# One more block-product chunk pair in the down projections, and a new order around it

**Profile.** How to read it: one execution, slowest core, us unless ns; L and a number is a source line. 1 busy time by engine, 2 the same in 40 slices (tenths; PEclk the granted TensorE clock), 3 DMA queues, 4 the chain that set the end, 5 groups by cost and what they waited for, 6 DMA issues and landing times.

```text
span 1765.6 us, 20086 instructions
## 1 busy us (share of the span) xinstructions
PE 1754.4 (99%) x7996; PEld 1456.2 (82%) x7996; DVE 1448.1 (82%) x1436; ACT 957.7 (54%) x1024; POOL 146.1 (8%) x185
## 2 busy tenths in 40 slices
PE   9999999999999999999999999999999999999998
PEld 7888888888888888888888888888888888888886
DVE  6999999999888777755855558999999999987676
ACT  5655565555555445744443447565555555564543
POOL 0011111111000000260000000111111111000000
PEclk9999999999999999999999999999999999999999
DMA  8566666666566666765544655666666666566664
GB/s 287 181 202 203 202 201 199 199 204 208 179 204 201 202 196 198 217 189 167 156 148 138 206 175 203 199 195 202 204 209 195 203 203 206 187 199 192 206 202 155
DMA packets 155773, 345.36 MB, mean 196 GB/s; under 512 B 10568, under 2 KB 11152, under 8 KB 155296
## 3 DMA queue, kind: packets, MB, share of 16 engines
q1 hardware_dynamic: 154832, 339.79, 61.8%
q0 software_dynamic: 736, 4.26, 0.7%
q10 hardware_dynamic: 112, 0.03, 0.0%
HBM read 341.94 MB, written 2.10 MB: 195 GB/s over the span
## 4 chain that ended last, share of the span: by engine, by line
PE 97%; DMA 1%; DVE 1%; ACT 0%; issue 0%; DVEq 0%; POOLq 0%; POOL 0%; SPq 0%
PE ps L1463 22%; PE ps L1465 22%; PE ps L1464 22%; PE ps L1698 7%; PE ps L1700 7%; PE ps L1699 7%; PE ps L1772 2%; PE ps L1774 2%; PE ps L1775 2%; PE ps L1633 1%; PE ps L1876 1%; DMA raw<-in_ffn_w_down_dram 1%; PE ps L1913 0%; PE ps L1559 0%; PE ps L1482 0%
## 5 line engine op out<-in xcount | busy, mean ns | idle before, releaser
L884 DVE TENSOR_TENSOR wlo<-raw,whi 128x1024 fp32r<-128x1024 f32 x440 | 541.1, 1249 | 167.5 <-ACT whi L486 166.3
L486 ACT ACTIVATE whi<-raw 128x1024 fp32r<-128x1024 f32 x440 | 456.5, 1056 | 277.1 <-DMA raw<-in_ffn_w_down_dram 156.7
L1463 PE MATMUL ps<-whi,xT_hi 128*128 128x512 f32 x1080 | 426.3, 395 | 0.1
L1465 PE MATMUL ps<-whi,xT_lo 128*128 128x512 f32 x1080 | 421.0, 390 | 0.0
L1464 PE MATMUL ps<-wlo,xT_hi 128*128 128x512 f32 x1080 | 420.5, 389 | 0.0
L1463 PE MATMUL ps<-whi,hT_hi 128*128 128x512 f32 x672 | 261.9, 390 | 0.0
L1465 PE MATMUL ps<-whi,hT_lo 128*128 128x512 f32 x672 | 261.5, 389 | 0.0
L1464 PE MATMUL ps<-wlo,hT_hi 128*128 128x512 f32 x672 | 261.4, 389 | 0.0
L1465 PEld LDWEIGHTS ps<-whi,xT_lo 128*128 128x128 f32 x1080 | 202.7, 188 | 42.9
L1463 PEld LDWEIGHTS ps<-whi,xT_hi 128*128 128x128 f32 x1080 | 202.8, 188 | 42.6 <-issue 1.1
L1464 PEld LDWEIGHTS ps<-wlo,xT_hi 128*128 128x128 f32 x1080 | 203.0, 188 | 40.3
(11 more groups left out here) (208 smaller groups left out, 2507.5 us busy)
## 6 DMA issues: line engine op xcount, KB each, us to landing
raw<-in_ffn_w_down_dram SPq DMA_DIRECT2D x136, 512.0 KB, 3.8
raw<-in_ffn_w_gate_dram SPq DMA_DIRECT2D x96, 512.0 KB, 3.8
raw<-in_ffn_w_up_dram SPq DMA_DIRECT2D x96, 512.0 KB, 3.7
raw<-in_w_in_dram SPq DMA_DIRECT2D x80, 512.0 KB, 3.7
srawB<-in_ffn_w_gate_dram SPq DMA_DIRECT2D x40, 512.0 KB, 4.9
srawB<-in_ffn_w_up_dram SPq DMA_DIRECT2D x40, 512.0 KB, 4.9
srawA<-in_ffn_w_gate_dram SPq DMA_DIRECT2D x40, 512.0 KB, 4.6
srawA<-in_ffn_w_up_dram SPq DMA_DIRECT2D x40, 512.0 KB, 4.6
```

The source lines that it names most:

```text
L486: nc.scalar.activation(hi_of(g), raw_of(g), ACT.Copy).then_inc(hi_ready, 1)
L884: V.tensor_tensor(lo_of(g), raw_of(g), hi_of(g).bitcast(f32), ALU.subtract).then_inc(lo_ready, 1)
L1463: mm(bank, a_hi, w_hi, start=start, stop=False, skip_group_check=skip)
L1465: return mm(bank, a_lo, w_hi, start=False, stop=stop, skip_group_check=skip)
```

**Timings so far.**

- time, median of 3 runs: 1766.92 us (1766.6 to 1767.27)
- span of the profiled execution: 1765.6 us
- PE busy: 1754.4 us (99%)
- DVE busy: 1448.1 us (82%)
- ACT busy: 957.7 us (54%)
- mean granted TensorE clock: 0.999 of full speed
- chain that ended last: PE 97%, DMA 1%, DVE 1%
- a group's three sums on DVE: 1226, 692 and 692 ns
- PE idle in 480 to 710 us: 0.7 us, once, for the low part of the first group's sums

**Computes.**

```python
D_MODEL, SEQ, D_FF = 2048, 256, 5632        # BATCH = DEPTH = 1, float32

def swiglu(h, w_gate, w_up, w_down):
    return (jax.nn.silu(h @ w_gate) * (h @ w_up)) @ w_down

def reference(x, ...):
    h = swiglu(rmsnorm(x, ffn1_pre_g), ffn1_w_gate, ffn1_w_up, ffn1_w_down)
    x = x + 0.5 * rmsnorm(h, ffn1_post_g)
    h = rmsnorm(x, mix_pre_g)
    q, f_logit, i, g, u = split(h @ w_in)
    y_rec = hgrn2_mixer(q, f_logit, i, g, ...)     # gated linear recurrence
    y_pool = pool_mixer(u, w_pool, pool_scale)     # causal pooling
    x = x + rmsnorm(concatenate([y_rec, y_pool]) @ w_out, mix_post_g)
    h = swiglu(rmsnorm(x, ffn2_pre_g), ffn2_w_gate, ffn2_w_up, ffn2_w_down)
    return x + 0.5 * rmsnorm(h, ffn2_post_g)
```

**Change tried.** Six chunk pairs in a column pair go by block products instead of five, so 32 plain chunks are left instead of 34. The groups stand four plain chunks apart instead of five. In the first column pair the two chunks joined to the last group's combination are now the last ones of the pair (`join_end`, which takes the place of `join` and `wide_end`); in the second pair one chunk is joined (`join_second`) and the last four go by `wide_split` as before. On DVE and ACT, the first group's low parts and its sum's high part come ahead of the plain chunk in front of the group instead of behind it, and the later groups' sums come behind that chunk instead of ahead of it. The slots of the rings and the conditions of some loads follow. The changed parts (the enlarged token sum buffers and moved scratch tiles are left out):

```diff
@@ -49,13 +49,13 @@
     return divmod(HSEQ[j][h] if j in HSEQ else h, 2)
 
 
-DP, DK0 = 5, 8
+DP, DK0 = 6, 8
 DORDER = list(range(DK0)) + list(range(DK0 + 2 * DP, FC))
 DL = len(DORDER)
-DGROUP = ((10, 15, 20, 25, 30), (8, 13, 18, 23, 28))
-RORDER = (6, 4, 2, 3, 0, 1, 7, 5)
-HORDER = (0, 1, 4, 2, 5, 6, 3, 7, 8, 9, 10)
-HPLACE = {5: 4, 8: 5, 11: 6, 14: 3, 16: 7, 19: 8, 23: 9, 27: 10}
+DGROUP = ((10, 14, 18, 22, 26, 30), (7, 11, 15, 19, 23, 27))
+RORDER = (6, 4, 5, 0, 1, 2, 3, 7)
+HORDER = (0, 1, 5, 2, 6, 7, 3, 8, 9, 4, 10)
+HPLACE = {5: 5, 8: 6, 11: 7, 15: 3, 16: 8, 19: 9, 22: 4, 24: 10}
 NS = len(PAIRS)
 UP = 16 + 2 * PLAIN * (FTILES - 1)
 NQ = NS * (FTILES - 1)
@@ -74,15 +74,13 @@
             return RING + g - b - 16 if g < b + 18 else (g - b) % 4
         if b <= g < b + 16:
             return ((g - b + 4) % RING if b == U1 else
-                    RORDER[g - b] if g < b + 8 else (6, 4, 7, 5, 0, 1, 2, 3)[g - b - 8])
+                    RORDER[g - b] if g < b + 8 else (6, 4, 5, 0, 7, 1, 2, 3)[g - b - 8])
         if d <= g < d + 2 * DL:
             i, p = divmod(g - d, DL)
             if not i and p < 4:
                 return (0, 1, 4, 5)[p]
-            if i and p < 2:
-                return 4 + p
-            if i and p >= DL - 2:
-                return (7, 5)[p - DL + 2]
+            if i:
+                return (2, 5)[p] if p < 2 else 7 if p == DL - 1 else (p + 1) % 4
             return (p - 2) % 4
     return RORDER[(g - IN) % RING]
 
...
@@ -294,7 +292,7 @@
                         if q >= 2:
                             sp.wait_ge(p_done, 7 * (NQ * f + q - 2) + products)
                         elif q == 1:
-                            sp.wait_ge(w_used, b + 12)
+                            sp.wait_ge(w_used, b + 13)
                         if col == B11:
                             sp.dma_start(sraw[a][:, B11:B11 + 2, :], part(0, PAIRS[s], j)).then_inc(s_in[a], 16)
                         else:
@@ -336,10 +334,10 @@
                 rows = w[0].rearrange("(c p) n -> p c n", p=P)
 
                 def sums(i, s):
-                    if s == 0:
-                        sp.wait_ge(w_used, b + DL * i + (2 if i else 4))
                     k = DK0 + 2 * s
                     for t, n, products in ((B11, 2 * i, 2), (T1, 2 * i + 1, 4)):
+                        if s == 0 and (t == T1 or not i):
+                            sp.wait_ge(w_used, b + DL * i + (2 if i else 4))
                         if s:
                             sp.wait_ge(d_done, 7 * (DP * (2 * f + i) + s - 1) + products)
                         sp.dma_start(sraw[0][:, t:t + 2, :], rows[:, k:k + 2, n * NT:(n + 1) * NT]).then_inc(d_in, 16)
@@ -348,12 +346,10 @@
                     for n in range(DL):
                         if i == 0 and n == 2:
                             sp.wait_ge(p_done, 7 * NQ * (f + 1))
-                        if i == 1 and n == 0:
+                        if i == 1 and n == 1:
                             sp.wait_ge(d_done, 7 * DP * (2 * f + 1))
-                        if i == 1 and n == DL - 2:
+                        if i == 1 and n == DL - 1:
                             sp.wait_ge(d_done, 7 * DP * (2 * f + 2) - 4)
-                        if i == 1 and n == DL - 1:
-                            sp.wait_ge(d_done, 7 * DP * (2 * f + 2) - 2)
                         if n == (6 if i else 8):
                             sums(i, 0)
                         if n - 4 in DGROUP[i][:-1]:
@@ -761,15 +757,15 @@
                             hidden_hi(f, 2)
                         if i == 0 and n == 9:
                             hidden_out(f, FTILES - 1)
-                        first = i == 0 and n + 1 == DGROUP[0][0]
-                        if n + 1 in DGROUP[i] and not first:
+                        if n == DGROUP[i][-1] + 2 + i:
+                            down_first_product(f, i)
+                        if n == DGROUP[i][0] - 2:
+                            down_block_hi(f, i, 0)
+                        if n == DGROUP[i][0] - 1:
+                            down_sum_hi(f, i, 0)
+                        hi(b + DL * i + n)
+                        if n + 1 in DGROUP[i][1:]:
                             down_block_hi(f, i, DGROUP[i].index(n + 1))
-                        if n == DGROUP[i][-1] + 2:
-                            down_first_product(f, i)
-                        hi(b + DL * i + n)
-                        if first:
-                            down_block_hi(f, 0, 0)
-                        if n + 1 in DGROUP[i]:
                             down_sum_hi(f, i, DGROUP[i].index(n + 1))
                         if i == 0 and n in HPLACE:
                             hidden_hi(f, HPLACE[n])
@@ -1271,25 +1267,23 @@
                         if i == 0 and n == 6:
                             down_token_sums_lo(f)
                             hidden_lo(f, 2)
+                        if n == DGROUP[i][-1] + 2 + i:
+                            down_combine(f, i)
                         if n == DGROUP[i][0] - 2:
                             down_block_sums(f, i, 0)
-                        if n + 1 in DGROUP[i]:
-                            if n + 1 > DGROUP[i][0]:
-                                down_block_sums(f, i, DGROUP[i].index(n + 1))
-                                down_block_lo(f, i, DGROUP[i].index(n + 1))
-                            elif i:
-                                down_block_lo(f, i, 0)
-                        if n == DGROUP[i][-1] + 2:
-                            down_combine(f, i)
+                        if n == DGROUP[i][0] - 1:
+                            down_block_lo(f, i, 0)
+                            down_sum_lo(f, i, 0)
                         lo(b + DL * i + n)
-                        if i == 0 and n + 1 == DGROUP[0][0]:
-                            down_block_lo(f, 0, 0)
-                        if n + 1 in DGROUP[i]:
+                        if n + 1 in DGROUP[i][1:]:
+                            down_block_sums(f, i, DGROUP[i].index(n + 1))
+                            down_block_lo(f, i, DGROUP[i].index(n + 1))
                             down_sum_lo(f, i, DGROUP[i].index(n + 1))
                         if i == 0 and n in HPLACE:
                             hidden_lo(f, HPLACE[n])
                     if i == 0:
                         dve.wait_ge(gain_in, 16 * (d + 1))
+                        dve.wait_ge(d_post, 8 * (2 * f + 1))
                         pair_middle(d, b + DL, b + DL + 2)
 
             dve.wait_ge(vcol_tr, 1)
@@ -1799,20 +1793,32 @@
                     if h in DGROUP[i]:
                         down_products(f, d, i, DGROUP[i].index(h))
 
-                def join(i):
-
-                    h = DGROUP[i][-1]
+                def join_end():
+
+                    i, h = 0, DGROUP[0][-1]
                     down_products(f, d, i, DP - 1)
-                    if i == 0:
-                        pe.wait_ge(h_lo, FTILES * f + FTILES)
-                    pe.wait_ge(lo_ready, b + DL * i + h + 2)
+                    pe.wait_ge(h_lo, FTILES * f + FTILES)
+                    pe.wait_ge(lo_ready, b + h + 2)
                     for n in range(2):
                         for t in range(TOK):
                             pe.wait_ge(d_post, 8 * (2 * f + i) + (2, 5, 7, 8)[2 * n + t])
                             for g in (h, h + 1):
-                                ins = wide(b + DL * i + g, n, t, DORDER[g], hT_hi, hT_lo, skip=True)
+                                ins = wide(b + g, n, t, DORDER[g], hT_hi, hT_lo, stop=g == DL - 1, skip=True)
                                 if n and t:
                                     ins.then_inc(w_used, 1)
+                        if n == 0:
+                            ins.then_inc(y_done, 1)
+
+                def join_second():
+
+                    h = DGROUP[1][-1]
+                    down_products(f, d, 1, DP - 1)
+                    pe.wait_ge(lo_ready, b + DL + h + 1)
+                    for n in range(2):
+                        for t in range(TOK):
+                            pe.wait_ge(d_post, 8 * (2 * f + 1) + (2, 5, 7, 8)[2 * n + t])
+                            ins = wide(b + DL + h, n, t, DORDER[h], hT_hi, hT_lo, skip=True)
+                    ins.then_inc(w_used, 1)
 
                 def before(h):
                     if h == 3:
@@ -1823,12 +1829,11 @@
 
                 wide_start(b, DORDER, hT_hi, hT_lo, ready)
                 wide_halves(b, DORDER, hT_hi, hT_lo, before, 2, DGROUP[0][-1], DGROUP[0][-1] - 1)
-                join(0)
-                wide_end(b, DORDER, hT_hi, hT_lo)
+                join_end()
                 wide_start(b + DL, DORDER, hT_hi, hT_lo, second_pair(d, b))
                 wide_halves(b + DL, DORDER, hT_hi, hT_lo, lambda h: group_before(1, h), 2, DGROUP[1][-1],
                             DGROUP[1][-1] - 1)
-                join(1)
+                join_second()
                 wide_split(b + DL, DORDER, hT_hi, hT_lo, last)
 
```

(6 more changed lines are left out.)

**Effect.** The edit cost 1.3% of the run time.

The changed kernel takes 1789.93 us (median of 4 runs, 1787.59 to 1792.89) against 1766.88 us before: a ratio of 1.013, 95% interval 1.0118 to 1.0142. That is 23.0 us slower. The prediction had the right sign and 1777.5 us; its range ended at 1782.

The account below looks back on a forecast made before the run. PE runs without a break in the down projections, so its matmul count and waits set the end. Saved matmuls and waits in two feed-forward blocks: -2.7 + 2 x (2.3 + 2.8 + 1.8) = +11.1 us, 1778; predicted 1777.5 us, range 1770 to 1782.

Parts of the forecast that it names:

- the right sign: Whole kernel: slower by over 0.2%, chance 0.86; within 0.2%, 0.08; faster by over 0.2%, 0.06.
- the seam: Between the column pairs, in each feed-forward block: PE waits 2.3 us, with 24 matmuls there to cover late gains.
- chunk 9: First column pair, each feed-forward block: its low part moves behind the first block's low parts; first products 1.8 us later.
- chunks 5 and 6: Second column pair, each feed-forward block: PE wants chunk 6 at 16.3 us, ready at 19.1 us; wait 2.8 us.
- The saved matmuls: Down projections: one more chunk pair by seven products instead of eight saves 12 matmuls of 0.227 us, 2.7 us.
- the block's sums can start about 10 us into the second pair: Second column pair: the last block transfer waits for chunk 1's use, some 5.5 us in; sums start about 10 us in.
- should still fit between groups: Down projections: VectorE's split work grows little and still fits between groups 15.7 us apart; no wait added.

**Why the sign was right and the size was not.**

The main cause of the measured slowdown is the order of VectorE's work (with ScalarE's) at three places of each feed-forward block (FFN). At the first group of each column pair the group's low parts came ahead of a plain chunk that TensorE needed sooner. At the seam of the pairs, the conversion of the second pair's chunk 1 stood ahead of the squares and gains that free two banks; it stood there before the change too, but TensorE then had 48 matmuls to do meanwhile and now has 24. With these orders mended and everything else of the change kept, the kernel fell from 1789.93 to 1771.07 us, 18.9 of the 23.0 us. The new order at the first groups alone, put into the kernel before, cost 8.5 us (1775.75 against 1767.22 us): some 2 us of waiting at chunk 9 of each first pair, but only 0.6 and 0.9 us in the second pairs. In the changed kernel the waits in the second pairs are 3.6 and 3.2 us. There the first group also stands one plain chunk earlier, and how that shares the cost with the order is not separated by a run.

The prediction had these three places and a sum of +11.1 us, where 23.0 were measured. The steps that failed: it put nothing down for the half clock behind a wait (4.8 us measured), it put nothing down for the last combination (3.4 us), and it made the wait at chunks 5 and 6 of the second pair too small (2.8 us in each block, 3.9 measured).

**The saved matmuls (predicted 2.7 us): agree with the account.** Twelve matmuls are gone, and they start 0.227 us apart. What the distances between starts in the down projections grew by, 26.1 us, less 2.7 is 23.4 us, against 23.6 us between the two profiled spans. No run took the saving alone.

**Place of the waits: right for chunk 9, the seam, and chunks 5 and 6; one place was missed.** Predicted were a wait of 2.3 us at the seam (the trace has 2.0 us, and 0.15 us until the starts are even again), 2.8 us at chunks 5 and 6, and a net 1.8 us at chunk 9 (1.7 and 2.4 measured, without the half clock and less what the kernel before lost there). Both engines did the work in the order in which the program lists it, even when the input of a later item lay ready: VectorE took the low part of the group's sum at 497.22 us and chunk 9's only at 499.42, while ScalarE's high parts for the chunks ran from 495.98; and ScalarE stood idle until 593.25 for chunk 1's transfer, with two banks finished at about 592.2 that it could have squared. The Trainium skill says so in "TensorE: Matmul & The Clock Gate", section "Architectural detail: the array is 16× 32×32, not 1× 128×128": the queues of ScalarE and VectorE are strictly first in, first out. The traces agree, by the times just given.

**The size at chunks 5 and 6 was too small: 2.8 us against 3.9 and 3.5 us between starts (without the half clock).** The step that failed was that the block's sums can start about 10 us into the second pair. In FFN1 they started 11.6 us in (608.45 against a pair that began at 596.82), because the second block transfer was issued 5.8 us in, at 602.62, and landed 5.8 us later, where 4.8 us was measured before. It was the last of three 512 KB transfers issued within 1.4 us. In the kernel before, only the two of the block were issued that closely; that this is what made it slower is not shown. In FFN2 the sums started 12.8 us in, as the half clock behind the seam's wait had put off chunk 1's use, and TensorE's need for chunk 6 with it.

**Nothing was put down for the clock, and that was 4.8 us.** Three of the waits were followed by 3.4 us at a granted clock of 0.50 (1.2 GHz), where matmuls started 0.43 us apart instead of 0.227, and each stretch cost 1.6 us on top of its wait: eight distances of 0.2 us. The Trainium skill, "TensorE: Matmul & The Clock Gate", section "Terms", puts the loss at the throttled time multiplied by one minus the ratio of the clocks. The trace nearly agrees: by that, 3.4 us at half clock would cost 1.7 us, and the chunk 9 of FFN1, which had the stretch, lost 1.6 us more than that of FFN2, which had the same wait of 2.42 us without it. The prediction counted a wait as if the matmuls behind it went on at full speed.

**The last combination was taken for free, and was 3.4 us (1.62 and 1.76).** In the second pair the banks are awaited after one chunk's matmuls in each instead of two. VectorE began to combine only after chunk 29's low part, 3.4 us after the last group's products had begun (698.77 to 702.15). Here ScalarE's copy of the first product came late (700.88), since it stood behind chunk 29's conversion (699.91), whose transfer had to land. This is read from the trace: an order with the combination ahead of chunk 29 was not run.

**VectorE "should still fit between groups": nearly.** One later group waited 0.7 us in the changed kernel, where a transfer for a group's sums landed late (both engines stood idle for it until 530.29), and with the orders mended all the waits for groups together are 0.9 us. The closer spacing thus costs something near 1 us, not 20.

By terms: predicted +11.1; add 4.8 for the clock, 3.4 for the combination, 2.1 for chunks 5 and 6 (7.7 without the clock, against 5.6), 1.2 for later groups, 0.5 for chunk 9, and take off 0.2 for the seam (4.4 against 4.6). That is 22.9, against 23.0 measured.

What stays open: the kernel with the orders mended is still 3.9 us above the kernel before (1771.07 against 1767.22), though it has 2.7 us of matmuls less. Between the profiled executions it is 3.7 us. Of these, 2.9 lie in the down projections, from their first matmul to their last, where the last combination alone adds 3.2 us; the other 0.8 us lie outside them and were not traced to a cause. Whether the six groups can end up faster than five, with the combination mended too, was not tried. The account gives the clock's part by the stretches that the profiles show; a kernel that keeps TensorE busy through the waits was not run either.

**What to carry to other kernels.**

When a helper engine works through a fixed list, walk the list with the time at which the consumer wants each item. An item moved one place forward delays by its own duration each item that it passes, and an average load of 82% says nothing on that. Ask also what covers a wait today: the order at the seam was old, and began to cost when half of the matmuls beside it went away. If the wait is of some 2 us on TensorE, price it with a stretch at half clock behind it as well: half of such waits here had one, at 1.6 us each. Before a reordering that comes with a saving is judged, run the new order alone in the old kernel: here that single run (1775.75 us) showed more loss, 8.5 us, than the saving of 2.7 us could make up.

**What the runs showed that was not expected.**

The granted clock fell behind some waits and not behind others of the same length. Behind the 2.42 us wait at chunk 9 of the changed kernel it was 0.50 in FFN1 and 1.00 in FFN2. Over the profiles of the changed kernel and of the four experiments, PE waited 1.9 us or more at 14 places in the down projections, and seven of them had a stretch at half clock behind them; none of the shorter waits, the longest 1.7 us, had. What decides it the traces do not show. The spread of the times follows: the changed kernel's four runs lie 5.3 us apart, and their mean granted clock goes from 0.997 for the shortest to 0.995 for the longest, while the kernel with the orders mended, with no wait over 0.8 us there, has its ten runs within 2.3 us.
